# Twelve small list writes of GpSimd moved across a stage border in a mixture-of-experts step

### What is the reference?

```python
def routed_experts(x2d, eidx, ew, w_gate, w_up, w_down):
    flat_e = eidx.reshape(A)                       # A = T * TOP_K, TOP_K = 6
    flat_t = jnp.arange(A, dtype=jnp.int32) // TOP_K
    order = jnp.argsort(flat_e)
    ...
    row_tok = jnp.zeros((P,), jnp.int32).at[dest].set(st)
    row_w = jnp.zeros((P,), x2d.dtype).at[dest].set(sw)
    ...
    def expert_block(args):
        xblk, e = args
        return swiglu(xblk, w_gate[e], w_up[e], w_down[e])

    yb = lax.map(expert_block, (xb, blk_e)).reshape(P, D)
    return jax.ops.segment_sum(yb * row_w[:, None], row_tok, num_segments=T)
```

### What was edited?

The twelve list writes of the last two token tiles (7 and 8) are issued by GpSimd at the end of its work in `trunk`, behind the gathers for experts 0 to 3, instead of in `experts`, six behind the first gather and six behind the second. The number of writes, their data and the semaphore are the same. The helper `listing` of `experts` goes; the one of `trunk` has the same body.

```diff
@@ -1756,6 +1756,8 @@
             for s in range(4):
                 pool.wait_ge(g_ok, s + 1)
                 g.indirect_dma_start(xg[s][:], None, h_rows, bass.IndirectOffsetOnAxis(ap=g_idx[s][:, 0:1], axis=0), bounds_check=XT - 1, oob_is_err=False).then_inc(x_in_e[s], 16)
+            listing(NT - 2)
+            listing(NT - 1)
 
         @block.scalar
         def _(act):
@@ -2317,15 +2319,8 @@
                 wait_alone(pool, y_dve, n)
                 g.indirect_dma_start(y_rows, bass.IndirectOffsetOnAxis(ap=s_idx[s][:, 0:1], axis=0), y_sb[:, c, :], None, bounds_check=8 * XT - 1, oob_is_err=False).then_inc(y_out[c], 16)
 
-            def listing(t):
-
-                for k in range(TOPK):
-                    g.indirect_dma_start(tok_list, bass.IndirectOffsetOnAxis(ap=slot_c[:, t, k:k + 1], axis=0), entry[:, t, k, :], None).then_inc(listed, 16)
-
             for s in range(W):
                 gather(s + 5, s, 2 * s + 2)
-                if s < 2:
-                    listing(NT - 2 + s)
                 if s >= 2:
                     put_rows(s - 1, s % 2, s - 2)
             with pool.Fori(1, more + (NE // W - 1)) as r:
```

### What did one profiled run look like?

One profiled execution on the slowest core, in us unless ns is written; L12 is line 12 of the kernel. 1 busy time (PEld: TensorE's weight loads), 2 busy tenths in 40 slices (PEclk: granted clock), 3 DMA queues, 4 the chain that ended last, 5 costly groups with the idle time before them and its releaser, 6 DMA issues. The chain is left out here.

```text
span 1801.4 us, 27255 instructions
## 1 busy us (share of the span) xinstructions
PE 1740.7 (97%) x9506; PEld 1340.0 (74%) x9506; DVE 1070.5 (59%) x1708; ACT 687.1 (38%) x1110; POOL 328.4 (18%) x282
## 2 busy tenths in 40 slices
PE   7999999999999998999999999999999999999896
PEld 7999999999955555997877566767676767676532
DVE  3112442625346554746588567777777777777478
ACT  3112222313145444302110355656565656565322
POOL 0000321403010000001137522222222222221102
PEclk9999999999999999999999999999999999999998
DMA  6332533444123122625251799999999999999396
GB/s 213 91 92 92 154 117 126 125 127 148 62 78 95 27 80 103 243 96 177 71 211 54 240 352 381 389 388 400 406 394 398 379 383 406 394 394 356 154 425 250
DMA packets 138960, 408.62 MB, mean 227 GB/s; under 512 B 29108, under 2 KB 90708, under 8 KB 120276
## 3 DMA queue, kind: packets, MB, share of 16 engines
q1 hardware_dynamic: 114660, 337.99, 50.9%
q0 software_dynamic: 21344, 52.59, 7.6%
q10 hardware_dynamic: 2880, 17.04, 2.3%
HBM read 359.75 MB, written 67.80 MB: 237 GB/s over the span
## 5 line engine op out<-in xcount | busy, mean ns | idle before, releaser
L2504 PE MATMUL e_Y<-mixT,e_aT 128*128 128x512 f32 x544 | 246.1, 595 | 3.8 <-ACT e_aT L2351 3.8
L2515 PE MATMUL e_G<-w_lo,xT_hi 128*128 128x512 f32 x528 | 205.7, 390 | 0.0
L2504 PEld LDWEIGHTS e_Y<-mixT,e_aT 128*128 128x128 f32 x544 | 103.3, 190 | 108.6 <-issue 103.5
L2431 DVE TENSOR_TENSOR w_lo<-wb,e_w_hi 128x1024 fp32r<-128x1024 f32 x132 | 155.4, 1220 | 10.3 <-ACT e_w_hi L2360 10.3
L2424 DVE TENSOR_TENSOR xT_lo<-e_T,xT_hi 128x1024 fp32r<-128x1024 f32 x66 | 80.8, 1225 | 133.3 <-ACT xT_hi L2355 133.3
L2431 DVE TENSOR_TENSOR w_lo<-wb,half_hi 128x1024 fp32r<-128x1024 f32 x128 | 150.8, 1220 | 9.9 <-ACT half_hi L2360 9.9
L1292 PE MATMUL banks<-x_hi,gw_hi 128*128 128x352 f32 x464 | 151.5, 327 | 1.4 <-DVE r_srg L1084 1.4
L181 PE MATMUL banks<-w_hi,x_hi 128*128 128x244 f32 x512 | 143.0, 279 | 9.4 <-DVE x_lo L235 8.6
L1292 PE MATMUL banks<-x_hi,gw_lo 128*128 128x352 f32 x464 | 148.9, 321 | 0.0
L1292 PE MATMUL banks<-x_lo,gw_hi 128*128 128x352 f32 x464 | 148.8, 321 | 0.0
L2355 ACT CAST xT_hi<-e_T 128x1024 fp32r<-128x1024 f32 x66 | 67.1, 1017 | 206.4 <-PE e_T L2493 206.4
(11 more groups left out here) (425 smaller groups left out, 3624.1 us busy)
## 6 DMA issues: line engine op xcount, KB each, us to landing
wb<-in_w_exp_gu SPq DMA_DIRECT2D x64, 2048.0 KB, 13.4
mixT<-in_w_exp_dn SPq DMA_DIRECT2D x68, 1024.0 KB, 12.3
yk<-d_y_rows SPq DMA_DIRECT2D x8, 3072.0 KB, 22.8
gw_sb<-in_w_gate SPq DMA_DIRECT2D x20, 512.0 KB, 6.6
d_proj<-o_sb SPq DMA_DIRECT2D x8, 1098.0 KB, 5.9
d_gateT<-r_g_out ACTq DMA_DIRECT2D x16, 528.0 KB, 2.6
pages<-in_cache_both SPq DMA_DIRECT2D x64, 128.0 KB, 2.0
wb<-in_w_exp_gu ACTq DMA_DIRECT2D x4, 2048.0 KB, 16.5
```

The lines of the kernel that those rows point to most:

```text
L2431: v.tensor_tensor(w_lo[s][:, :, at_k, :], w_gu[s][:, :, at_k, :], w_hi[c][:, :, at_k, :].bitcast(F32), ALU.subtract).then_inc(w_lo_ok, 1)
L2504: mm = t_.matmul(Y[q][:], aT[:, c, k, :], w_d[:, s, k, q * 512:(q + 1) * 512], start=k == 0, stop=k == 1)
L2515: mm = t_.matmul(G[c], x[:, c, k, :], w[:, :, k, :], start=k == 0 and i == 0, stop=k == KD - 1 and i == 2)
```

### How fast was the old version?

| what | value |
|---|---|
| time, median of 3 runs | 1806.53 us (1803.45 to 1810.44) |
| profiled execution: its time, its span | 1803.45 us, 1801.4 us |
| TensorE (PE) busy | 1740.7 us, 97% of the span |
| VectorE (DVE), ScalarE (ACT), GpSimd (POOL) busy | 1070.5, 687.1, 328.4 us |
| 960 to 1016 us, end of `trunk`: PE, POOL busy | 53.59, 31.06 of 56 us |
| 1016 to 1060 us, head of `experts`: PE, POOL busy, DMA share | 40.41, 21.72 of 44 us, 0.93 |
| 1200 to 1700 us, `experts`: PE busy, DMA share | 499.06 of 500 us, 0.93 |
| the twelve list writes of L2323: duration, issue to landing (min/median/max) | 957/962/1657 ns, 2.8/6.8/9.4 us |
| the 68 result scatters of L2318: issue to landing (min/median/max) | 2.5/10.4/16.2 us |

### Did it help?

Slower: a run takes 0.54% more time than it did.

The change made the kernel slower: 1815.68 us median (1813.75 to 1818.05, 6 runs) against 1807.08 us before (1803.45 to 1811.34, 6 runs), a ratio of 1.0054 with a 95% interval of 1.0041 to 1.0067. The two medians alone give 1.0048; 27 runs of the change were made in all (1813.10 to 1821.77 us, mean 1817.0), and their mean over that of the six runs before (1807.2) gives the 1.0054. The forecast was 1806.5 us with a range of 1801 to 1813.

The account below looks back on a forecast made before the run. The prediction took TensorE to bound the routed experts; +2.8 us at the stage border and -2.8 us from the stall at the experts' head summed to 0, so no change: 1806.5 us, range 1801 to 1813.

Parts of the forecast that it names:

- The border: End of the routing stage: twelve list writes end 2.8 us after TensorE, so the expert stage opens 2.8 us later.
- the sum: Whole kernel: +2.8 us at the stage's opening and -2.8 us at the experts' head make 0, no change.
- The slower rival: Routing stage's end also waits for the last write's landing: opens 11 us late, scatter stays late, about 1817 us; chance 0.08.
- The stall at the head: Start of the experts: first result scatter, issued some 6 us earlier with the same landing time, gives back 2.8 us.
- TensorE bounds the experts, whatever GpSimd does: Routed experts, 1200 to 1700 us: TensorE busy 499.06 of 500 us, about 10 us per expert whatever GpSimd does.

Follow-up runs that it names:

- the one in which the stall fell on the second scatter: The kernel before, with the last six list writes (token tile 8) behind the first result scatter instead of ahead; 1806.71 us against 1808.0, ratio 0.999.

### Why was the prediction wrong?

The forecast was no change, 1806.5 us, from a stage border that costs 2.8 us and a stall of TensorE at the head of the experts that gives 2.8 us back. Measured: 1815.68 us, 8.6 us above before by the medians.

**The border: the step that failed.** The prediction let the stage wait until GpSimd had prepared its last write, 1.4 us ahead of an opening at 1019.3 us. GpSimd had prepared it by 1019.42 us, later than the 1017.9 us it gave (1002.5 us and twelve times 1.26 us make 1017.6), because two of the twelve were slow (1.46 and 1.97 us). That is a small miss. But the stage opened at 1027.78 us. The main cause of the result is this: at the end of a stage GpSimd drains, its drain lasted until 2.3 us after the last list write had landed (landing at 1024.5 us, drain's end at 1026.8 us), and all engines wait for it before the next stage opens. TensorE was idle for 12.65 us and not 1.62 us, 11.0 us more, four times the 2.8 us of the sum. The runs bear it out. With twelve extra writes at that place and nothing else moved, TensorE was idle for 15.3 us and the kernel took 1825.32 us against 1808.0. With only six of the writes moved, all prepared 3.5 us before TensorE ended, it was still idle for 5.42 us. And over four kernels whose last transfer landed 5.8 to 8.6 us behind its start, the drain ended 1.9 to 2.5 us behind the landing, while the time since the last preparation ranged from 6.7 to 10.1 us. Open is one run: where GpSimd waited for all list writes before it drained, the drain took 4.8 us more, and not 2. A landing is far behind the preparation in these traces: the last write of the change was prepared in 0.96 us and landed 6.0 us behind its start, and 8.6 us with the twelve extra ones. The Trainium skill, "DMA: Bandwidth & Descriptors", section "Anatomy of one DMA — SWDGE (gpsimd) path", says that a transfer's semaphore can't fire until its last byte is confirmed landed; no run here takes that part of the time by itself.

**The slower rival had the main mechanism, and its numbers came out in part by luck.** The prediction named a border that waits for the last landing as the strongest way to slower, and gave it 11 us at the border and 1817 us in all; 11.0 us and 1815.68 us were measured. Slower by over 0.5% had a chance of 0.08. But its 11 us came from a landing of up to 9.4 us and no drain behind it, where 6.0 us of landing and 2.3 us of drain were measured, behind a preparation that ended 1.5 us later. Its total kept the stall at the head, which in fact went away, and left out the lower clock and the late weights, which took its place. The trace of before could have told: a drain of GpSimd stood there for 10.6 us and ended at 1009.2 us, 6.7 us after GpSimd's last preparation. I had read only the engine's busy rows, in which a drain doesn't show.

**The stall at the head: it went away, as forecast, but its steps were not those given.** The first result scatter stood behind the list writes, took 16.2 us to land, and cost TensorE 2.83 us. The prediction had it start some 6 us earlier in the stage and land as slowly as before. It started 19.1 us behind the stage's first transpose and not 21.9, only 2.8 us earlier, as the slow first expert delayed its data; and it landed in 7.7 us. With the old 16.2 us it would have been back at 1063.3 us, just ahead of ScalarE, which came to fill the buffer at 1064.04 us; most of the margin is the faster landing, which the prediction did not count on. The stall also cost more than was counted: behind it the next products ran at a lower granted clock (0.85 over the 10 us from 1058), and eight of them took 5.21 us and not 3.43. Together that is 4.6 us: this expert took 14.65 us from its first transpose to the next expert's, where 10.04 us is the rule. With the extra writes at the border and the list writes still among the experts the stall and its clock cost 7.4 us.

**The clock: left out of the sum.** Over the longer idle time the granted clock fell (0.65 over the border, 0.78 over the first 12 us of the experts), so the eight transposes took 1.94 us and not 1.06 and the twelve products behind them 6.87 us and not 5.15, which is 2.6 us. With products added that kept TensorE busy at the border these went back to 1.06 and 5.15 us, at full clock. The price did not grow with the idle time: it was 2.6 us behind 5.42 and 12.65 us of idle time, 2.7 behind 15.3 and 1.6 behind 17.8, and nothing behind the 1.62 us of the kernel before. The Trainium skill has this in "TensorE: Matmul & The Clock Gate", section "Part 1: The HAM clock gate (the "warmup" mystery)": the gate has two levels, 1.2 and 2.4 GHz, and an idle array falls to the lower one. The trace agrees: the same eight transposes took 1.94 us behind the idle time and 1.06 us without it, near the two to one of these levels.

**TensorE bounds the experts, whatever GpSimd does: too simple.** It was busy for 499 of 500 us, but its weights come just in time: ScalarE waited for them 50 times in the trace after, up to 2.8 us. In the worst case TensorE was late by 1.2 us: from one expert's first transpose to the next's it took 11.24 us and not 10.04.

```profile
1142.38 1.04 PE L2488 MATMUL e_T<-ident,xg 128*128 128x128 f32 x8
1150.11 3.67 PE L2499 MATMUL e_Y<-mixT,e_aT 128*128 128x512 f32 x8 [0.97 <-issue]
1153.62 1.04 PE L2488 MATMUL e_T<-ident,xg 128*128 128x128 f32 x8
```

Over the trace after, eight experts took longer than 10.04 us, by 2.7 us in all. How far this is an effect of the change is open. Two traces of the kernel before had 0 and 25 such waits of ScalarE, the kernel with twelve extra writes had 8; but these three, which all had the stall at the head, lost 0 to 0.3 us of TensorE's time, while the four kernels without it lost 0.5 to 3.0 us, and the one in which the stall fell on the second scatter 1.2 us. A stall of TensorE gives the weights time to get ahead, so that taking it away may give part of the gain back; with one trace of most kernels that is a guess, not a finding.

**The sum as the traces have it.** Border +11.0, clock behind it +2.6, late weights +2.7, stall and its clock -4.6, and 0.6 us spread over the parts ahead and behind: 12.3 us between the two spans. The experts as a whole took 683.3 us against 682.6, so nearly the whole difference is the border. The medians differ by 8.6 us, since the profiled execution of before was 3.6 us under its median.

### What carries over to other kernels?

Work that an engine only starts is not done at a stage's end: before moving a DMA of GpSimd ahead of a border, add its landing and the drain behind it (8.3 us from the start of the last write here, 8.8 to 11.1 us in the other kernels with list writes last and no wait for them), not its preparation (0.96 us), and compare that with the engine that ends the stage. Look for the drain's own record under the line that ends the block, since the busy rows leave it out. An idle time of several microseconds on TensorE is then paid twice, the second time in clock: 1.6 to 2.7 us here.

### What did the runs show of the hardware?

With list writes of 128 entries of 8 bytes each close by, a result scatter of GpSimd landed much later than their bytes suggest. The first result scatter took 16.2 and 16.7 us to land in two traces of the kernel before, and 21.6 us with twelve extra writes ahead of the stage as well. It took 7.7 us in all three kernels with no list write among the experts, and 8.7 us with six, the last of them started 8.2 us ahead of it. With six that ended 6 us ahead of it and six more right behind it, it took 13.5 us, and the second scatter, right behind those, 21.6 us. Why is not shown: the small entries, the place in GpSimd's order and the weights' load at that moment were not tried apart.
